# Head transposes and pooling products moved into the projection's stream of products

### Which function is being tuned?

```python
# first layer
proj = h @ w_in                                   # 1024 x 5120
u_pool, z_pool, q, k, v, z_attn, m_pool, m_attn = jnp.split(proj, splits, axis=-1)
d = moving_mean(u_pool, windows=(2, 4, 8, 16)) - u_pool      # 4 groups of 128 columns
y_pool = einsum('bsgc,gcd->bsgd', d, w_grp) * pool_scale * silu(z_pool) @ w_pool_up
y_attn = causal_softmax_attention(partial_rope(q), partial_rope(k), v)   # 8 heads of 64
y_attn = (y_attn * silu(z_attn)) @ w_attn_up
x = x + gate * ((sigmoid(m_pool) * y_pool + sigmoid(m_attn) * y_attn) @ w_out)
...
# forget-gate mixer, 16 heads of 64
q, k, v, f, z = jnp.split(h @ w_in, [W, 2 * W, 3 * W, 3 * W + 16], axis=-1)
c = cumsum(log_sigmoid(f + b_f), axis=1)
p = softmax(where(causal, q @ k.T * scale + c[:, None] - c[None, :], NEG))
x = x + ((p @ v) * silu(z)) @ w_out
```

### What does the change do?

The head transposes can be made in two parts (`first`, `end`). In the first stage their TensorE part stands ahead of job 4, the differences ahead of job 6 and the mixing products ahead of job 8, these now into banks 6 and 7; the copies stand in the hooks of jobs 3, 5 and 7. In the forget stage the transposes of the queries stand ahead of job 5, behind a wait for `f_cc` (the copy of the forget sums out of bank 4), and those of the keys ahead of job 6. TensorE now waits for the gated pooling result before the attention.

```diff
@@ -349,8 +349,9 @@
                 base["turn_act"] += self.na
                 base["turn_dve"] += self.nd
 
-            def pe(self, pe):
-                for i, (key, srcs, _, _) in enumerate(self.groups):
+            def pe(self, pe, first=0, end=None):
+                for i in range(first, self.n if end is None else end):
+                    key, srcs, _, _ = self.groups[i]
                     if i >= 4:
                         pe.wait_ge(turn_dve if i % 2 else turn_act, (self.bd if i % 2 else self.ba) + (i - 4) // 2 + 1)
                     for j, src in enumerate(srcs):
@@ -359,8 +360,8 @@
                             last = nc.tensor.transpose(bank[4 + i % 4][:, at_:at_ + 128], src(tt), ident[:, :])
                     last.then_inc(turn_ready, 1)
 
-            def act(self, act):
-                for i in range(0, self.n, 2):
+            def act(self, act, first=0, end=None):
+                for i in range(first, self.n if end is None else end, 2):
                     key, _, dest, how = self.groups[i]
                     src = bank[4 + i % 4][:, :]
                     act.wait_ge(turn_ready, self.b + i + 1)
@@ -371,8 +372,8 @@
                         last = nc.scalar.activation(dest, src, ACT.Copy, scale=how)
                     last.then_inc(turn_act, 1)
 
-            def dve(self, dve):
-                for i in range(1, self.n, 2):
+            def dve(self, dve, first=0, end=None):
+                for i in range(first + 1, self.n if end is None else end, 2):
                     key, _, dest, how = self.groups[i]
                     src = bank[4 + i % 4][:, :]
                     dve.wait_ge(turn_ready, self.b + i + 1)
@@ -1219,8 +1220,7 @@
             T1.wait(act)
             act.dma_start(BAND, t["band"]).then_inc(band_in, 16)
             act.dma_start(GRP, t["w_pool_grp"][0].rearrange("g c d -> c g d")).then_inc(band_in, 16)
-            P1.act(act)
-            TQ1.act(act)
+            P1.act(act, {3: lambda: TQ1.act(act)})
             A1.act(act)
             TY1.act(act)
             TA1.act(act)
@@ -1352,8 +1352,7 @@
                 link_act(act, nc.scalar.activation(FA, FA, ACT.Exp, scale=-1.0))
                 nc.scalar.activation(FA, FA, ACT.Ln, bias=1.0).then_inc(f_ln, 1)
 
-            P6.act(act, {2: forget})
-            TQ6.act(act)
+            P6.act(act, {2: forget, 4: lambda: TQ6.act(act, 0, 4), 5: lambda: TQ6.act(act, 4)})
             A6.act(act)
             TO6.act(act)
             OUT6.splits(act)
@@ -1430,20 +1429,26 @@
             modulation(4)
             modulation(5)
             T1.dve(dve)
-            P1.dve(dve, {0: lambda: rope(dve, P[:, :, 1024:1536], cos0, sin0, 8, TT),
-                         1: lambda: rope(dve, P[:, :, 1536:2048], cos0, sin0, 8, TT)})
-            dve.sem_inc(roped1, 1)
+            def keys1():
+                rope(dve, P[:, :, 1536:2048], cos0, sin0, 8, TT)
+                dve.sem_inc(roped1, 1)
+
+            def pooled():
+                dve.wait_ge(d_made, 1)
+                for g in range(4):
+                    last = nc.vector.tensor_copy(scr[:, 256 * g:256 * g + 256],
+                                                 bank[4 + g // 2][:, 256 * (g % 2):256 * (g % 2) + 256])
+                last.then_inc(d_copied, 1)
+
+            def pool_gated():
+                dve.wait_ge(y_made, 1)
+                for tt in range(TT):
+                    last = nc.vector.tensor_tensor(P[:, tt, 0:512], bank[6 + tt][:, :], P[:, tt, 512:1024], ALU.mult)
+                last.then_inc(y_gated, 1)
+
+            P1.dve(dve, {0: lambda: rope(dve, P[:, :, 1024:1536], cos0, sin0, 8, TT), 1: keys1,
+                         3: lambda: TQ1.dve(dve), 5: pooled, 7: pool_gated})
             P1.wait(dve)
-            TQ1.dve(dve)
-
-            dve.wait_ge(d_made, 1)
-            for g in range(4):
-                last = nc.vector.tensor_copy(scr[:, 256 * g:256 * g + 256], bank[4 + g // 2][:, 256 * (g % 2):256 * (g % 2) + 256])
-            last.then_inc(d_copied, 1)
-            dve.wait_ge(y_made, 1)
-            for tt in range(TT):
-                last = nc.vector.tensor_tensor(P[:, tt, 0:512], bank[2 + tt][:, :], P[:, tt, 512:1024], ALU.mult)
-            last.then_inc(y_gated, 1)
             A1.dve(dve)
             A1.wait(dve)
 
@@ -1748,10 +1753,10 @@
             def forget_sums():
                 dve.wait_ge(f_c, 1)
                 nc.vector.tensor_copy(FC, bank[4][0:16, 0:S]).then_inc(f_cc, 1)
-
-            P6.dve(dve, {1: forget_in, 2: forget, 4: forget_sums})
+                TQ6.dve(dve, 0, 4)
+
+            P6.dve(dve, {1: forget_in, 2: forget, 4: forget_sums, 5: lambda: TQ6.dve(dve, 4)})
             P6.wait(dve)
-            TQ6.dve(dve)
             A6.dve(dve)
             A6.wait(dve)
             nc.vector.tensor_tensor(O[:, :, :], O[:, :, :], P[:, :, 3072:4096], ALU.mult).then_inc(g6, 1)
@@ -1904,27 +1909,36 @@
             pe.wait_ge(h1, 1)
             T1.pe(pe)
             pe.wait_ge(ada_used, 6)
-            P1.pe(pe, T1)
-            pe.wait_ge(roped1, 1)
+            def heads1():
+                pe.wait_ge(roped1, 1)
+                pe.wait_ge(proj_act, P1.ba + 2)
+                TQ1.pe(pe)
+
+            def differences():
+                pe.wait_ge(band_in, 32)
+                pe.wait_ge(proj_act, P1.ba + 4)
+                TQ1.wait(pe)
+                for g in range(4):
+                    out = bank[4 + g // 2][:, 256 * (g % 2):256 * (g % 2) + 256]
+                    nc.tensor.matmul(out, P[:, 0, g * 128:g * 128 + 128], BAND[:, g, 0:256], start=True, stop=False,
+                                     skip_group_check=True)
+                    last = nc.tensor.matmul(out[:, 128:256], P[:, 1, g * 128:g * 128 + 128], BAND[:, g, 256:384], start=False,
+                                            stop=True, skip_group_check=True)
+                last.then_inc(d_made, 1)
+
+            def mixed_groups():
+                pe.wait_ge(d_copied, 1)
+                for tt in range(TT):
+                    for g in range(4):
+                        last = nc.tensor.matmul(bank[6 + tt][:, g * 128:g * 128 + 128],
+                                                scr[:, 256 * g + 128 * tt:256 * g + 128 * tt + 128], GRP[:, g, :], start=True,
+                                                stop=True, skip_group_check=True)
+                last.then_inc(y_made, 1)
+
+            P1.pe(pe, T1, {4: heads1, 6: differences, 8: mixed_groups})
             P1.wait(pe)
-            TQ1.pe(pe)
             TQ1.wait(pe)
-
-            pe.wait_ge(band_in, 32)
-            for g in range(4):
-                out = bank[4 + g // 2][:, 256 * (g % 2):256 * (g % 2) + 256]
-                nc.tensor.matmul(out, P[:, 0, g * 128:g * 128 + 128], BAND[:, g, 0:256], start=True, stop=False,
-                                 skip_group_check=True)
-                last = nc.tensor.matmul(out[:, 128:256], P[:, 1, g * 128:g * 128 + 128], BAND[:, g, 256:384], start=False,
-                                        stop=True, skip_group_check=True)
-            last.then_inc(d_made, 1)
-            pe.wait_ge(d_copied, 1)
-            for tt in range(TT):
-                for g in range(4):
-                    last = nc.tensor.matmul(bank[2 + tt][:, g * 128:g * 128 + 128],
-                                            scr[:, 256 * g + 128 * tt:256 * g + 128 * tt + 128], GRP[:, g, :], start=True,
-                                            stop=True, skip_group_check=True)
-            last.then_inc(y_made, 1)
+            pe.wait_ge(y_gated, 1)
             A1.pe(pe)
             A1.wait(pe)
             pe.wait_ge(gated1, 1)
@@ -2150,9 +2164,17 @@
                 nc.tensor.matmul(bank[4][0:16, 128:256], FL(1), ident[:, :], start=False, stop=True,
                                  skip_group_check=True).then_inc(f_c, 1)
 
-            P6.pe(pe, T6, {4: forget_sums})
+            def queries6():
+                pe.wait_ge(f_cc, 1)
+                pe.wait_ge(proj_act, P6.ba + 3)
+                TQ6.pe(pe, 0, 4)
+
+            def keys6():
+                pe.wait_ge(proj_act, P6.ba + 5)
+                TQ6.pe(pe, 4)
+
+            P6.pe(pe, T6, {4: forget_sums, 5: queries6, 6: keys6})
             P6.wait(pe)
-            TQ6.pe(pe)
             TQ6.wait(pe)
             A6.pe(pe)
             pe.wait_ge(g6, 1)
```

### Where does the old version spend its time?

How to read it: one execution, slowest core, us unless ns; L and a number is a source line. 1 busy time by engine, 2 the same in 40 slices (tenths; PEclk the granted TensorE clock), 3 DMA queues, 4 the chain that set the end, 5 groups by cost and what they waited for, 6 DMA issues and landing times.

```text
span 2289.7 us, 26821 instructions
## 1 busy us (share of the span) xinstructions
PE 2091.6 (91%) x10004; PEld 1737.1 (76%) x10004; DVE 1574.0 (69%) x1773; ACT 1315.8 (57%) x1397; POOL 27.5 (1%) x44
## 2 busy tenths in 40 slices
PE   6997697789989889999999999999999989988596
PEld 4786586678877778888888878888888777877585
DVE  5545573644447578888888898888888834554564
ACT  5443357343444467777777777777777644443242
POOL 0000200000000000000000000000000000000000
PEclk9999799999999999999999999999999989998698
DMA  9652441145545159899999999999999936243100
GB/s 354 226 197 84 149 165 56 63 140 185 196 135 183 56 185 376 325 371 340 354 352 354 368 322 380 328 365 331 370 340 357 339 131 203 61 145 114 37 1 28
DMA packets 231625, 518.89 MB, mean 227 GB/s; under 512 B 12052, under 2 KB 23296, under 8 KB 231424
## 3 DMA queue, kind: packets, MB, share of 16 engines
q1 hardware_dynamic: 223360, 507.94, 62.4%
q10 hardware_dynamic: 7520, 7.85, 1.1%
q0 software_dynamic: 672, 2.11, 0.3%
HBM read 516.80 MB, written 1.06 MB: 226 GB/s over the span
## 4 chain that ended last, share of the span: by engine, by line
PE 87%; DVE 7%; ACT 3%; issue 2%; DMA 1%; DVEq 0%; SPq 0%; ACTq 0%
PE bank L392 25%; PE bank L393 24%; PE bank L394 24%; PE bank L494 2%; PE bank L1050 2%; PE bank L1062 1%; PE bank L299 1%; PE bank L2098 1%; PE bank L506 1%; DMA ring<-in_w_ada 1%; DVE WL L889 1%; PE bank L520 1%; PE bank L518 1%; PE bank L516 1%; PE bank L359 1%
## 5 line engine op out<-in xcount | busy, mean ns | idle before, releaser
L889 DVE TENSOR_TENSOR WL<-ring,WH 128x2048 fp32r<-128x2048 f32 (+1 forms) x487 | 1106.3, 2281 | 406.3 <-ACT WH L885 404.7
L885 ACT ACTIVATE WH<-ring 128x2048 fp32r<-128x2048 f32 (+1 forms) x487 | 929.1, 1909 | 458.1 <-PE bank L394 435.8
L392 PE MATMUL bank<-WH,XTH 128*128 128x512 f32 (+2 forms) x1936 | 764.3, 395 | 22.3 <-issue 7.6
L393 PE MATMUL bank<-WL,XTH 128*128 128x512 f32 (+2 forms) x1936 | 752.5, 389 | 0.0
L394 PE MATMUL bank<-WH,XTL 128*128 128x512 f32 (+2 forms) x1936 | 751.5, 388 | 0.0
L392 PEld LDWEIGHTS bank<-WH,XTH 128*128 128x128 f32 x1936 | 372.1, 192 | 99.1 <-issue 21.1
L394 PEld LDWEIGHTS bank<-WH,XTL 128*128 128x128 f32 x1936 | 371.5, 192 | 74.6
L393 PEld LDWEIGHTS bank<-WL,XTH 128*128 128x128 f32 x1936 | 372.4, 192 | 72.6 <-issue 1.9
L392 PE MATMUL bank<-WH,HTH 128*128 128x512 f32 x588 | 234.1, 398 | 21.7 <-DVE WL L889 17.3
L393 PE MATMUL bank<-WL,HTH 128*128 128x512 f32 x588 | 230.8, 393 | 0.0
L394 PE MATMUL bank<-WH,HTL 128*128 128x512 f32 x588 | 230.7, 392 | 0.0
(11 more groups left out here) (356 smaller groups left out, 1467.3 us busy)
## 6 DMA issues: line engine op xcount, KB each, us to landing
ring<-in_od_we_gate SPq DMA_DIRECT2D x112, 1024.0 KB, 6.5
ring<-in_od_we_up SPq DMA_DIRECT2D x112, 1024.0 KB, 6.6
ring<-in_od_we_down SPq DMA_DIRECT2D x112, 1024.0 KB, 6.2
ring<-in_w_in SPq DMA_DIRECT2D x20, 1024.0 KB, 5.1
ring<-in_fox_w_in SPq DMA_DIRECT2D x16, 1024.0 KB, 5.3
ring<-in_nsa_w_in SPq DMA_DIRECT2D x14, 1024.0 KB, 5.0
ring<-in_w_ada SPq DMA_DIRECT2D x12, 1024.0 KB, 13.9
ring<-in_ev_w_in SPq DMA_DIRECT2D x12, 1024.0 KB, 5.2
```

Source lines behind the costliest of these rows:

```text
L392: nc.tensor.matmul(out, x[0], wt[0][:, k, :], start=start, stop=False, skip_group_check=check)
L393: nc.tensor.matmul(out, x[0], wt[1][:, k, :], start=False, stop=False, skip_group_check=check)
L885: nc.scalar.activation(wh, slot_ap(n, nk, width), ACT.Copy).then_inc(hi_made, 1)
L889: nc.vector.tensor_tensor(wl, slot_ap(n, nk, width), wh.bitcast(F32), ALU.subtract).then_inc(lo_made, 1)
```

### How fast was the old version?

| what | us |
|---|---|
| median of 3 runs | 2293.26 (2291.57 to 2293.74) |
| profiled execution, its own time | 2291.57 |
| its span in the trace | 2289.7 |
| TensorE busy | 2091.6 (91%) |
| VectorE busy | 1574.0 (69%) |
| ScalarE busy | 1315.8 (57%) |
| projection of the first stage, 135 to 155: TensorE, VectorE, ScalarE busy | 20.00, 8.62, 10.83 |
| behind it, 180 to 190: the same | 6.94, 3.90, 3.15 |
| projection of the forget stage, 1920 to 1940: the same | 20.00, 9.17, 9.31 |
| behind it, 1940 to 1960: the same | 16.78, 12.08, 13.37 |

### Faster or slower?

The edit hardly moved the run time (-0.17%).

The changed kernel takes 2288.1 us (median of 22 runs, 2283.54 to 2292.85) beside 2292.23 of the kernel before in the same sessions (22 runs, 2289.94 to 2296.26). The ratio is 0.9983, 95% interval 0.9977 to 0.999: 4.1 us or 0.18% faster.

The account below looks back on a forecast made before the run. The prediction took TensorE to set the time where the change acts. Net gains of 3.7 us in the first stage and 0.3 in the forget stage made 4.0, so 2289.3 us, range 2287.0 to 2291.6.

Parts of the forecast that it names:

- The forget stage gives almost nothing: Forget stage: 5.76 us go behind the stream, 3.8 of transposes return and a 1.7 us stall comes; net gain 0.3 us.
- forecast 1.7: Forget stage: the queries' transposes wait for the forget sums' copy, a new stall of 1.7 us (1.09, 0.41, about 0.2).
- 4.0 forecast: Whole kernel: gain of both stages together, 3.7 us in the first stage and 0.3 in the forget stage.
- The rest behind the first stage's stream: First stage: copy 1.09, handing over 0.15, first scores 0.55; first maximum about 1.8 us behind the stream instead of 12.4.
- The products put back into the stream: First stage: 16 transposes (1.9), differences (2.9) and mixing products (2.06) return into the projection's stream, costing 6.9 us.
- instead of 3.7: First stage: net gain of 3.7 us, from 10.6 that go behind the stream and 6.9 that return into it.
- VectorE and ScalarE are busy under half of the projection: Projection's stretches: TensorE is busy throughout at full clock, VectorE and ScalarE under half of them.
- nothing is given back later: Behind each stage: an attention follows in which the ring of weights is full, so none of the gain is lost later.
- The worry for the slow side: Other four insertions: each also drains the stream for 1.7 us, 6.8 in all, and the time becomes 2296.1 us.

### Why was the prediction right, and where its terms were off?

**The main cause.** The change is 4.1 us faster because in the first stage TensorE no longer waits for ScalarE and VectorE behind the projection. Before, three round trips (the head transposes' copies, the differences' copy, the gating of the pooling) stood between the stream's last product and the attention's first maximum, 12.4 us with their products; now 2.3. The products that moved into the stream cost 6.2 us there. So the first maximum comes 3.9 us earlier: with the head transposes alone moved it is 1.7, with the pooling alone 2.2. With this part of the change alone the trace shows the weight stream 3.4 us ahead behind the attention and 3.6 to 3.7 from 330 us to the end; that kernel measured 2.7 us faster (ratio 0.9987, 0.9978 to 0.9996).

**The forget stage gives almost nothing, as forecast.** Behind its stream 5.8 us go, but 32 transposes (3.5 us) come back into it, and the queries' transposes wait until VectorE has copied the forget sums, which it does only after ScalarE has copied out the job that just ended: TensorE stands still for 1.6 us in the middle of the stream (1.09 of ScalarE, 0.42 of VectorE, the rest hand-over; forecast 1.7). That nets 0.3 us with this part alone and 0.6 with both. The time of the kernel with this part alone, 1.4 us below the kernel before (ratio 0.9993, 0.9984 to 1.0002), can't confirm so small a gain; the trace does. With the same transposes placed one job later the stall is gone and the stage gains 2.15.

**The sum.** 3.4 and 0.3 to 0.6 make 3.7 to 4.0 beside 4.0 forecast and 4.1 measured (0.9977 to 0.999 is 2.3 to 5.3 us). That the gain came within 0.1 us of the forecast is luck: the interval is 3 us wide, the clock moves single executions by as much, and two terms were off against each other.

**Terms that were off, in amounts that cancelled.** The rest behind the first stage's stream was put at 1.8 us and is 2.3: the estimate took one unit of scores (0.55), but VectorE's first maximum starts 1.1 us after the scores. The products put back into the stream were put at 6.9 and cost 6.2. The sum took whole pieces of the chain; such a piece ends with the full 0.38 us of its last product, though the mixing products start 0.11 apart, and in a stream the next product starts meanwhile. That this is all of the difference is my reading. So the stage was ahead by 3.9 at the first maximum instead of 3.7.

The forecast also said that VectorE and ScalarE are busy under half of the projection. For ScalarE in the first stage that was wrong (10.83 of 20 us), without harm: TensorE waits for neither engine at the three places where products were put into that stream.

The step that failed is the sentence that nothing is given back later: of the 3.9 us 0.5 are gone at the first product behind the attention. The attention itself doesn't take them. From its first maximum to the first transpose behind it pass 16.5 us in all eight traces. From that transpose to the next weight product pass 4.9 us before and 5.5 with the first stage's change. The chain has the first four transposes, first with the first stage's change alone, then before:

```profile
203.32 1.10 PE bank L299 x4
```

```profile
207.29 0.64 PE bank L299 x4
```

Stretches of 4 us (columns: us, then busy and count of TensorE, its weight loads, VectorE, ScalarE, GpSimd, granted clock, share and GB/s of the transfers), in the same order:

```profile
204.00:208.00 4.00, 2.07 (x10) 1.70 (x10) 1.73 (x4) 1.68 (x4) 0.00 (x0) 0.50 0.00 0
```

```profile
204.00:208.00 4.00, 1.02 (x10) 0.92 (x10) 2.77 (x4) 0.05 (x1) 0.35 (x2) 1.00 0.00 0
```

TensorE had stood idle from the end of the attention, and the low level was granted before the transposes in the one, and behind the first eight of them in the other. It isn't a price of the change: with the first stage as before and only the forget stage's transposes moved, each a job later than in the change, the weight products ahead of this attention and behind it started 34.70 us apart instead of 34.20, with the clock down at the same transposes.

**The worry for the slow side didn't come true.** It was that each insertion stalls like the one behind the forget sums. In the traces the two weight products around each of the other four start 1.90, 2.76, 1.94 and 1.90 us apart, beside 0.23 elsewhere in the stream. That is the time of the products put in, and no wait is seen: their inputs are at least one job old.

**A cost that could have come and didn't.** ScalarE loads its table for the exponential for 1.28 us. Before, it had time for that while the pooling ran; after, the load starts at 186.59, behind the last copy, and the first exponential at 188.41, when its maximum is there. 0.5 us are to spare. The Trainium skill, "ScalarE: Activation LUTs", section "What ACT_TABLE_LOAD costs", gives about 1283 ns for the load, and the trace agrees with its 1.28 us. It adds a drain of about 1380 ns; here the load starts 0.02 us behind the last copy and ScalarE is idle for only 0.54 us behind it, so the trace doesn't agree on that, and the measurement decides.

### What carries over to other kernels?

Work that waits for other engines' round trips is worth moving into a stream that keeps TensorE busy: its products still cost their time there (6.2 us here), the waits cost nothing. Place each piece at least one whole job behind the copy that it needs; a piece that needs the copy of the job just finished stops the stream for the length of two engines' copies (1.6 us here, against none one job later). Where the gain is some microseconds in two thousand, read it from the stretch where it is made, since the clock moves the whole by as much.

### What did the runs show that I had not expected?

The low clock makes unchanged code differ by 2 to 3 us. The profile of after lost 2.5 us between 354 and 429 us and 2.0 between 1825 and 1888, where the low level lasted longer, gained 1.9 in the last mixer's projection, and its start-up was 0.8 longer; 4.0 of gain in the two stages became 2.1 at the end of that trace. The 29 runs of the kernel before, which are one program, spread over 2289.99 to 2296.88 us, the fastest eleven at a mean granted clock of 0.954 and the slowest four at 0.950. The Trainium skill, "TensorE: Matmul & The Clock Gate", section "What's actually happening", says that the gate's window is free-running and does not start with the kernel. By that rule the same idle time can fall otherwise on it in each execution. The traces agree so far as they go: before and after begin the last mixer's projection equally long after their start, to 0.02 us, and have the low level 25.3 and 22.2 us long in it; over all eight traces it lasts from 15.6 to 25.3 us in that code. Moving two groups of transposes by one job gave 2.15 us where they stand, beside 0.3 before the move, and the time fell by far more: 7.1 us below the kernel before with the first stage as it was, 9.1 with it changed (6 runs). In both traces 4.5 to 4.6 us of that are gained behind the stage in code that is the same, 3.6 of them in the last mixer's projection, where the low clock is shorter. Whether that part comes from the edit or would outlive the next one is open.
